# Eight of the twelve blocks of the modulation matrix move into the first projection

### Which function is being tuned?

```python
def adaln(x, c, g, w, b):
    mod = c @ w + b
    shift, scale, gate = jnp.split(mod, 3, axis=-1)
    h = rmsnorm(x, g) * (1 + scale[:, None, :]) + shift[:, None, :]
    return h, gate[:, None, :]
```

### Which lines change?

- Modulation now loads and multiplies only the first four blocks (`EARLY = 4`). All 9 tiles of x have a buffer of their own, and no load of w_ada or x waits for room. The order of the loads is written out by hand. TensorE multiplies a block after every second tile.
- ScalarE squares tile t+1 before it normalises tile t. The copy from PSUM into xn_T moves to VectorE, which takes the statistics of tile t+1 first.
- The 16 small matmuls of layer 0 stay at the end of the stage; c_T and the biases stay in SBUF behind it.
- The first projection has a function of its own, `attention_inputs`, in straight code without loops. A chunk's rows are cut in three pieces of 364, 364 and 360 in place of four of 272, so it takes three PSUM banks, and two banks are free for the other eight blocks. SyncE loads one block behind the weights of each chunk from the fifth on, into xn_T, which is no longer needed once h is split; TensorE multiplies it after a chunk, from the fourth to the eleventh. The sums of gates are added straight onto the biases in gate_parts; those of layer 1's shift and scale are turned by 4 small matmuls after the next chunk.

Core of the diff (of the new function, what SyncE and TensorE do, and VectorE's part for one block):

```diff
+T3 = 364
+PARTS = ((0, T3), (T3, 2 * T3), (2 * T3, T))
-NW = 4
+EARLY = 4
 def modulation(nc, bank, io, k, u_T):
-        x_t = sb("x_tiles", [P, 2, D])
+        x_t = sb("x_tiles", [P, NT, D])
...
             @block.scalar
+                square(0)
+                for t in range(NT):
+                    n, b = n_rows(t), t % 2
                     act.wait_ge(ms_done, t + 1)
+                    act.activation(stat[0:n, t, 2:3], stat[0:n, t, 1:2], ACT.Sqrt).then_inc(std_done, 1)
+                    if t + 1 < NT:
+                        square(t + 1)
                     act.wait_ge(rstd_done, t + 1)
+                    act.activation(x_n[0:n, b, :], x_t[0:n, t, :], ACT.Copy, scale=stat[0:n, t, 3:4]).then_inc(xn_done, 1)
...
             @block.vector
                 dve.memset(c_rows[:], 0.0).then_inc(c_zero, 1)
+                dve.memset(k["gate_parts"][:], 0.0).then_inc(c_zero, 1)
...
+def attention_inputs(nc, bank, io, k, xn_T, u_T):
+    LATE = (4, 5, 6, 7, 8, 9, 10, 11)
+    AT, back = 3, ROPE
...
+            @block.sync
+                for m in range(N_M):
+                    if m >= 2:
+                        sp.wait_ge(w_hi_done, m - 1)
+                        sp.wait_ge(w_lo_done, m - 1)
...
+                    sp.dma_start(w_raw[:, m % 2, :, :], ...).then_inc(w_in[m % 2], 16)
+                    j = m - AT - 1
+                    if 0 <= j < len(LATE):
+                        if j == 0:
+                            sp.wait_ge(lo_done, KC)
+                            sp.wait_ge(hi_done, KC)
+                        if j >= 2:
+                            sp.wait_ge(part_done, j - 1)
+                        sp.dma_start(w_ada[:, j % 2, :, :], ada_block(io, LATE[j])).then_inc(ada_in[j % 2], 16)
...
+                def keep_part(j):
+                    f = LATE[j]
+                    dve.wait_ge(part_done, j + 1)
+                    if j in turned:
...
+                        dve.tensor_copy(mod_raw, bank[:, 6, :]).then_inc(part_out, 1)
+                    else:
+                        gate = k["gate_parts"][:, f // 6, 512 * (f % 6 - 4):512 * (f % 6 - 4) + 512]
+                        dve.tensor_tensor(gate, gate, bank[:, 6, :], ALU.add).then_inc(part_out, 1)
...
+            @block.tensor
+                def chunk(m):
+                    b = m % 2
+                    pe.wait_ge(w_hi_done, m + 1)
+                    pe.wait_ge(w_lo_done, m + 1)
+                    if m >= 2:
+                        pe.wait_ge(u_out, 2 * m - 2)
+                    for kc in range(KC):
+                        if m == 0:
+                            pe.wait_ge(lo_done, kc + 1)
+                        for q, (r0, r1) in enumerate(PARTS):
+                            mm = split_matmul(pe, bank[:, 3 * b + q, 0:r1 - r0], w_hi[:, b, kc, :], w_lo[:, b, kc, :],
+                                              x_hi[:, kc, r0:r1], x_lo[:, kc, r0:r1], kc == 0, kc == KC - 1)
+                    mm.then_inc(u_done, 1)
+                def part(j):
+                    pe.wait_ge(ada_in[j % 2], 16 * (j // 2 + 1))
+                    if j:
+                        pe.wait_ge(part_out, j)
...
+                for m in range(N_M):
+                    chunk(m)
+                    j = m - AT
+                    if j - 1 in turned:
+                        turn(j - 1)
+                    if 0 <= j < len(LATE):
+                        part(j)
```

More of the change, by code:

```diff
@@ L113, in n_rows @@
         def n_rows(t):
-            return NS if isinstance(t, int) and t == 8 else P
+            return NS if t == 8 else P
         with nc.Block() as block:
@@ L118, in _, with load_x, load_w @@
             def _(sp):
+                def load_x(t):
+                    src = io["x_sample"] if t == 8 else io["x_prompt"][t * P:t * P + P, :]
+                    sp.dma_start(x_t[0:n_rows(t), t, :], src).then_inc(x_in[t], 16)
+                def load_w(f):
+                    sp.dma_start(w_ada[:, f, :, :], ada_block(io, f)).then_inc(w_in[f], 16)
+                load_x(0)
                 sp.dma_start(k["ident"][:], io["ident"]).then_inc(ident_in, 16)
[L120 removed]
+                load_x(1)
+                sp.wait_ge(c_zero, 2)
                 sp.dma_start(c_rows[0:1, :], io["c_prompt"]).then_inc(c_in, 16)
                 sp.dma_start(c_rows[1:1 + NB, :], io["c_sample"]).then_inc(c_in, 16)
[L124 to L138 removed]
+                load_w(0)
+                load_x(2)
+                load_x(3)
+                load_w(1)
                 for name, _, _ in CONSTS:
@@ L161, in _, with square @@
+                sp.wait_ge(gate_b_in, 32)
             @block.scalar
             def _(act):
[L163 to L166 removed]
+                def square(t):
+                    n, b = n_rows(t), t % 2
+                    act.wait_ge(x_in[t], 16)
                     if t >= 2:
                         act.wait_ge(x_turned, t - 1)
[L169 to L170 removed]
+                    act.activation(x_n[0:n, b, :], x_t[0:n, t, :], ACT.Square, accum_out=stat[0:n, t, 0:1]).then_inc(sq_done, 1)
@@ L231, in _, with turn, part @@
                 pe.wait_ge(ident_in, 16)
+                def turn(t):
+                    n, b = n_rows(t), t % 2
+                    pe.wait_ge(xn_done, t + 1)
+                    if t >= 2:
+                        pe.wait_ge(x_out, t - 1)
+                    for kc in range(KC):
+                        mm = pe.transpose(bank[:, 4 + 2 * b + kc // 4, P * (kc % 4):P * (kc % 4) + n],
+                                          x_n[0:n, b, P * kc:P * kc + P], k["ident"][0:n, 0:n])
+                    mm.then_inc(x_turned, 1)
+                def part(f):
+                    pe.wait_ge(w_in[f], 16)
+                    if f >= 2:
+                        pe.wait_ge(part_out, f - 1)
+                    for kc in range(KC):
+                        g = kc % 4
+                        mm = pe.matmul(bank[32 * g:32 * g + 32, f % 2, :], c_T[:, kc, :], w_ada[:, f, kc, :],
+                                       start=(kc < 4), stop=(kc >= 4), tile_position=(0, 32 * g))
+                    mm.then_inc(part_done, 1)
                 pe.wait_ge(c_in, 32)
@@ L235, in _ @@
                 mm.then_inc(c_turned, 1)
+                turn(0)
                 pe.wait_ge(c_copied, 1)
-                for f in range(12):
-                    if f < NT:
-                        n, b = n_rows(f), f % 2
-                        pe.wait_ge(xn_done, f + 1)
-                        if f >= 2:
-                            pe.wait_ge(x_out, f - 1)
-                        for kc in range(KC):
-                            mm = pe.transpose(bank[:, 4 + 2 * b + kc // 4, P * (kc % 4):P * (kc % 4) + n],
-                                              x_n[0:n, b, P * kc:P * kc + P], k["ident"][0:n, 0:n])
-                        mm.then_inc(x_turned, 1)
-                    pe.wait_ge(w_in[f % NW], 16 * (f // NW + 1))
-                    if f >= 2:
-                        pe.wait_ge(part_out, f - 1)
-                    for kc in range(KC):
-                        g = kc % 4
-                        mm = pe.matmul(bank[32 * g:32 * g + 32, f % 2, :], c_T[:, kc, :], w_ada[:, f % NW, kc, :],
-                                       start=(kc < 4), stop=(kc >= 4), tile_position=(0, 32 * g))
-                    mm.then_inc(part_done, 1)
+                for t in range(1, NT):
+                    turn(t)
+                    if t % 2 and t < 2 * EARLY:
+                        part(t // 2)
                 pe.wait_ge(feat_in, 16 * 10)
@@ L258, in _ @@
                 pe.wait_ge(k["consts_in"], 16 * (len(CONSTS) - 1))
-                pe.wait_ge(part_out, 12)
-                pe.wait_ge(x_out, NT)
-                for layer in range(2):
-                    for ch in range(16):
-                        mm = pe.matmul(bank[:, 6 + layer, 9 * ch:9 * ch + 9],
-                                       mod_raw[:, 6 * layer + ch // 4, P * (ch % 4):P * (ch % 4) + P], k["sel_sum"][:, 0:9],
-                                       start=True, stop=True)
-                    mm.then_inc(modt_done, 1)
+                pe.wait_ge(part_out, EARLY)
```

237 lines of the change are left out of this document (164 added, 73 removed).

### Where does the old version spend its time?

The page is one execution under the profiler, slowest core; times in us unless marked ns, Lnnn a source line. Parts: engine busy times, 40 slices in busy tenths (PEclk is TensorE's granted clock), DMA queues, the critical chain, the costliest instruction groups (busy, mean ns, idle before and its releaser), DMA issues. The chain is left out here.

```text
span 1728.0 us, 26291 instructions
## 1 busy us (share of the span) xinstructions
PE 1413.8 (82%) x10739; PEld 1128.7 (65%) x10739; DVE 793.1 (46%) x1256; ACT 520.4 (30%) x740; POOL 181.9 (11%) x164
## 2 busy tenths in 40 slices
PE   4669999668898888971899999989969999730797
PEld 1259999457777777760455555558759999730585
DVE  1141010526446263662778878632265510459532
ACT  3322121314334232330222222233342231571332
POOL 0010000000000000002323233002110000035022
PEclk8859999679999999995999999999979999975799
DMA  9911110111010010008787876354221110100421
GB/s 325 375 38 49 49 37 11 41 48 31 25 30 0 24 30 24 0 0 275 270 282 273 309 288 250 119 187 125 84 71 41 45 49 0 49 0 0 161 94 65
DMA packets 102273, 180.39 MB, mean 104 GB/s; under 512 B 14229, under 2 KB 68379, under 8 KB 94010
## 3 DMA queue, kind: packets, MB, share of 16 engines
q1 hardware_dynamic: 88378, 95.50, 17.3%
q0 software_dynamic: 13824, 83.89, 13.2%
HBM read 162.10 MB, written 14.65 MB: 102 GB/s over the span
## 5 line engine op out<-in xcount | busy, mean ns | idle before, releaser
L80 PE MATMUL bank<-in_x_hi,in_w_hi 128*128 128x272 f32 x992 | 290.2, 292 | 19.9 <-DVE in_x_lo L413 19.9
L82 PE MATMUL bank<-in_x_hi,in_w_lo 128*128 128x272 f32 x992 | 289.0, 291 | 0.0
L81 PE MATMUL bank<-in_x_lo,in_w_hi 128*128 128x272 f32 x992 | 287.5, 290 | 0.0
L80 PEld LDWEIGHTS bank<-in_x_hi,in_w_hi 128*128 128x128 f32 x992 | 188.7, 190 | 20.6 <-issue 19.7
L81 PEld LDWEIGHTS bank<-in_x_lo,in_w_hi 128*128 128x128 f32 x992 | 189.2, 191 | 0.0
L82 PEld LDWEIGHTS bank<-in_x_hi,in_w_lo 128*128 128x128 f32 x992 | 188.5, 190 | 0.0
L1071 DVE STREAM_TRANSPOSE u_T<-ckv_pages 128x512 f32<-128x512 f32 x256 | 155.6, 675 | 33.8 <-DMA ckv_pages<-in_cache_ckv,page_parts 20.5
L403 DVE TENSOR_TENSOR in_w_lo<-in_w_raw,in_w_hi 128x1024 fp32r<-128x1024 f32 x31 | 38.0, 1225 | 239.3 <-ACT in_w_hi L355 239.2
L1159 PE MATMUL bank<-u_T 32*64 32x512 f32 x2560 | 144.4, 600 | 0.0
L1003 POOL DMA_INDIRECT ckv_pages<-in_cache_ckv,page_parts x64 | 60.1, 939 | 770.3 <-POOLq L1699 670.5
L80 PE MATMUL bank<-out_w_hi,out_g_hi 128*128 128x512 f32 (+1 forms) x288 | 114.6, 398 | 7.2 <-DVE out_w_lo L1396 7.1
(11 more groups left out here) (257 smaller groups left out, 2509.1 us busy)
## 6 DMA issues: line engine op xcount, KB each, us to landing
u_T<-in_w_ada SPq DMA_DIRECT2D x12, 2048.0 KB, 15.1
in_w_raw<-in_r_w_in SPq DMA_DIRECT2D x16, 512.0 KB
in_w_raw<-in_a_w_in SPq DMA_DIRECT2D x15, 512.0 KB
x_tiles<-in_x_prompt SPq DMA_DIRECT2D x8, 512.0 KB, 10.4
gated<-u_T SPq DMA_DIRECT2D x4, 1024.0 KB, 4.1
u_T<-gated SPq DMA_DIRECT2D x8, 512.0 KB
u_T<-in_a_w_o SPq DMA_DIRECT2D x8, 512.0 KB, 8.5
out_x_in<-in_x_prompt SPq DMA_DIRECT2D x8, 512.0 KB, 4.6
```

The costliest lines, as they stand in the source:

```text
L80: pe.matmul(out, w_hi, x_hi, start=start, stop=False)
L81: pe.matmul(out, w_hi, x_lo, start=False, stop=False)
L82: return pe.matmul(out, w_lo, x_hi, start=False, stop=stop)
```

### What were the times without the change?

| | |
|---|---|
| median of 3 runs | 1727.18 us (1726.6 to 1727.97) |
| profiled execution | 1729.77 us, of which the span shown is 1728.0 |
| granted TensorE clock, mean | 0.907 |
| modulation, to the projection's first load | 108.45 us |
| first projection, to the next stage's start | 196.05 us |

### What was expected?

Modulation was taken as bound by w_ada and x loads to about 88 us, then 20 us of TensorE and VectorE work. Stage gain 50.4 less projection growth 15.4 gave 35.0 us: 1692.5 us, range 1683 to 1703.

### Faster or slower?

The edit saved 1.8% of the run time.

The changed kernel takes 1695.95 us (median of 4 runs, 1694.17 to 1697.82); the kernel before, timed beside it, 1726.89 (4 runs, 1723.85 to 1727.97). The ratio is 0.9819, with a 95% interval of 0.9801 to 0.9838: 30.9 us faster. Predicted were 1692.5 us and a range of 1683 to 1703. The profiled execution took 1695.76 us with a span of 1694.0, 34.0 less than the span of before; predicted were 35.0 less.

A forecast was written before the change was run, and what follows sets the result against it.

The forecast's parts named there:

- The end of the stage: End of modulation: projection's first load at 58 us, the middle of 53.2 (full clock) and 62.6 (half clock), instead of 108.45.
- full-clock chain: Modulation's turn, square, normalise per tile, 3.7 us each; tile 7 lands at 38, turn 8 ends at 47.7.
- I expect them to be issued under w_ada traffic and cost no gap: Modulation loads: twelve constants, issued one by one at about 0.6 us each, leave no gap in the traffic.
- the rival with half clock: Modulation at half clock to its end: stage ends at 62.6 us, gain 30.4, time 1696.8; chance 0.25.
- The work moved to VectorE: Modulation's xn_T copies, 1.2 to 1.4 us per tile, are free unless VectorE becomes the one waited for.
- The blocks and turned parts: First projection: eight added blocks cost 14.8 us, added turns 3.4, twelve entries and exits 1.2.
- The three pieces: First projection: pieces of 364 columns instead of 272 make a chunk 11.82 us, 0.29 less; 4.0 us come back.
- First load to first matmul: Start of the first projection: the time between these two stays 10.65 us.
- The loads and the straight code: First projection: w_ada loads under it cost nothing, and straight code instead of loops changes nothing either way.
- The clock that falls at each interruption: Rival, projection: clock halves at each of twelve interruptions, 47 us on top, time 1740; chance 0.03.
- Full clock with loads that keep up: Rival, modulation: stage ends at 53.2 us, gain 39.8, time 1687.4; chance 0.2.
- Loads that hold the stage longer: Rival, modulation: constants' gap or VectorE's copy holds the stage 5 to 8 us more, 1697.5 to 1700; chance 0.12.

The follow-up runs named there:

- e1: The changed kernel without the eight late blocks, their loads, matmuls and turned parts: 1675.56 us.
- e2: The changed kernel with the late blocks' loads still issued, but without their matmuls and turned parts: 1675.18 us.
- e5: The changed kernel with the constants loaded behind the last x tile instead of between w_ada blocks 1 and 2: 1697.79 us.
- e8: The changed kernel with ScalarE squaring tile t+1 after normalising tile t instead of before: 1695.51 us, projection's first load at 53.94.
- e9: e8 with the copies of turned tiles to xn_T back on ScalarE: 1694.70 us, projection's first load at 59.59.
- e3: The kernel before with only w_ada blocks 0 to 3, the rest of the stage in its old order: 1701.13 us, first load at 81.53.
- e4: The kernel before with only the first projection's rows cut into 364, 364 and 360, loops kept: 1723.09 us.
- e10: e3 with blocks 2 and 3 and x tiles 2 and 3 issued ahead of the small loads: 1694.66 us, first load at 75.87.
- e6: e5 with x tiles 2 to 8 also issued ahead of the blocks: 1691.36 us, first load at 52.30.
- e11: The changed kernel plus x tiles early, constants last, third x_normed buffer, two w_raw chunks loaded in modulation, second projection in thirds: 1683.84 us, ratio 0.973.

### Why was the prediction right?

**The end of the stage: right in the time, and in part by luck.** The prediction put the last turn between 47.7 us (full clock) and 53.7 (half clock, for which it shows no links) and took the middle, 50.7, because both levels occur in the stage. It ended at 50.15, but not halfway between the two. It is the full-clock chain, link by link and 2.5 us late: turn 6 ended at 44.23 for 41.6, turn 7 at 47.66 for 45.2, turn 8 at 50.15 for 47.7, with turns of 1.09 us and a granted 1.00 from 42 us on. Late was the load of tile 7, near 40.8 instead of 38. The stretch at half clock (0.50 at 35 to 41 us) fell into ScalarE's wait for that load and cost nothing. So two errors met: a mean of two clocks that this chain did not see, and a load priced 2.8 us too short. The small matmuls alone had both levels: 5.46 us, for 5.2 in the middle; with 3.71 and 4.11 us in e1 and e2, that is chance as well. The last steps to the first load were put at 1.5 and took 1.57.

"I expect them to be issued under w_ada traffic and cost no gap" was wrong of the constants: behind them the loads came at 315 GB/s instead of 391, and with them moved away tile 7 no longer waits for its load (e5). The chain as written has the wait of turn 6 for tile 7, but takes the order of the squares that makes it as given; with the squares behind, the small matmuls begin 3.3 us earlier (e8).

By the time alone, the rival with half clock (1696.8 us) lies closer to the measured 1695.95 than the 1692.5 predicted. The trace decides between them: the first load went out at 57.45 us, for 58 predicted and 62.6 by the rival.

**The work moved to VectorE: right that it is free, silent on what it gains.** VectorE held ScalarE up by 1.35 us at 23.14 and by 0.28 at 43.37, and both times a longer wait, for a load and for a turn, followed, so that it cost nothing. With the squares behind, the copies are worth 5.65 us at the first load and 7.2 at the small matmuls (e9). The prediction counted the whole stage from bytes and the new chain, so it did not need the share; how far off the bytes' share was in mind, the expectation of e3 shows.

**The projection: right, with two terms that offset.** The blocks and turned parts cost 19.7 us for 19.4. The three pieces gave back less than 4.0: a chunk is 0.22 us shorter (11.89 against 12.11), 3.1 over 14 chunks, and 3.2 for the projection in e4. The line between 272 and 512 columns had given 164.2 ns per matmul for a measured 165.1. First load to first matmul took 9.69 us instead of 10.65, which made up the missing 1.0. That is luck: the first load was split 4.04 us after its issue instead of 5.00, and in e1 to e10 it took 3.98 to 4.74.

**The loads and the straight code: right at nothing.** Plain chunks beside the loads take 11.89 us, as without them (e1), and straight code and loops differ by 0.4 us in the whole projection (e1, e4).

**The rivals.** The clock that falls at each interruption is excluded by the granted 1.00 over 150 us. Half clock to the end of the modulation came true only for the last 3.9 us of the small matmuls. Full clock with loads that keep up had the right chain, but its load of tile 7 came 2.8 us late. Loads that hold the stage longer are what happened, through the constants as that rival had it, but by 2.5 us and not by 5 to 8.

**The median.** Spans fell by 34.0 us and medians by 30.9: the profiled execution of before took 1729.77 us, 2.9 above the median of its four runs, and that of after 0.2 below its own.

### What carries over to other kernels?

When a load is moved out of a stage, first ask what the stage is without it: here leaving the blocks out gave 27 of 51 us, and the order of issue, the tile buffers with two tiles per block, and which engine copies gave most of the rest. Work put ahead on an engine that takes its instructions in order brings its own wait with it (e8). Small loads held up the large ones behind them here; put last, they were themselves waited for, 1.4 us in e6 and e11. And a time that lands on a forecast does not confirm its terms: compare the links of the chain one by one, and say at which clock each ran.

### What did the hardware show unexpectedly?

Loads of small rows keep the DMA engines just as busy and cut what they move: 315 GB/s at a share of 1.12 behind the constants, 391 with them moved away. A stream of matmuls with a weight load each was interrupted by others at 0.1 to 0.2 us per interruption, at a granted 1.00 throughout. Its pace had two values for the same instructions: 11.89 us per chunk, and 12.00 in all chunks of e2; e5 started with 12.00 and had 11.89 for its last chunk alone, and from its first block on its chunks have the lengths of the changed kernel (13.95 and 14.75). What sets it stays open. The granted clock of the first 28 us is listed as 1.00, yet the turns at 9.53 and 17.57 in the changed kernel took 1.97 and 1.94 us, as the one at 37.50 did at 0.50: there the length of a turn tells more than the listed clock.
